# Own keys and values of the sample group in one masked matmul per group

**Profiler page.** The page is one execution under the profiler, slowest core; times in us unless marked ns, Lnnn a source line. Parts: engine busy times, 40 slices in busy tenths (PEclk is TensorE's granted clock), DMA queues, the critical chain, the costliest instruction groups (busy, mean ns, idle before and its releaser), DMA issues.

```text
span 2726.0 us, 47005 instructions; the slowest of 8 cores (2689.7 to 2726.0 us)
## 1 busy us (share of the span) xinstructions
PE 2507.6 (92%) x14560; PEld 1216.0 (45%) x14560; DVE 1834.7 (67%) x3255; ACT 1581.4 (58%) x2682; POOL 697.4 (26%) x1266
## 2 busy tenths in 40 slices
PE   6589999999979999989999999969997999999897
PEld 3255544544435554544444444435443444444343
DVE  3834787748774578754888468854885748874891
ACT  4744557655674454755558455764565745594551
POOL 1401562113231166201322123211231113221130
PEclk9789999999989999989999999989998999999898
DMA  7678788999879878789988999899999999889795
GB/s 160 104 139 159 135 160 136 196 172 167 133 121 201 161 135 154 137 193 190 161 152 166 179 202 155 134 193 178 174 155 175 187 200 165 150 151 192 144 153 139
DMA packets 148882, 440.08 MB, mean 161 GB/s; under 512 B 30368, under 2 KB 48672, under 8 KB 148256
## 3 DMA queue, kind: packets, MB, share of 16 engines
q0 software_dynamic: 103968, 335.65, 74.8%
q1 hardware_dynamic: 44672, 101.42, 12.9%
HBM read 734.18 MB, written 46.56 MB: 286 GB/s over the span
## 4 chain that ended last, share of the span: by engine, by line
PE 71%; DMA 10%; ACT 5%; issue 5%; DVE 5%; POOL 3%; SPq 1%; DVEq 0%; ACTq 0%; POOLq 0%
PE ps L619 66%; DMA wslot<-wdn_r 3%; DMA xin<-xp 2%; DMA biasp<-nbias 2%; PE ps L635 2%; DMA wslot<-wup_r 1%; POOL cvs L1601 1%; ACT Sb L1133 1%; PE ps L763 1%; POOL tmps L1599 1%; ACT L900 1%; DMA xin<-xspill 1%; PE ps L811 1%; DMA wslot<-win_r 1%; DMA biass<-biass 1%
## 5 line engine op out<-in xcount | busy, mean ns | idle before, releaser
L619 PE MATMUL ps<-h,wslot 128*128 128x512 bf16 x6272 | 1442.2, 384 | 33.0 <-DMA wslot<-win_r 13.2
L619 PEld LDWEIGHTS ps<-h,wslot 128*128 128x128 bf16 x6272 | 605.6, 99 | 743.2 <-issue 75.9
L1281 DVE SCALAR_TENSOR_TENSOR cvr<-ps,smalls,cvr 128x512 f32<-128x512 f32 x1024 | 700.2, 746 | 137.3 <-ACT cvr L1015 136.0
L1015 ACT ACTIVATE cvr<-ps,smalls 128x512 f32<-128x512 f32 x512 | 395.8, 780 | 271.8 <-PE ps L619 268.9
L619 PE MATMUL ps<-A,wslot 128*128 128x512 bf16 x2048 | 464.2, 385 | 35.9 <-DMA wslot<-wdn_r 27.1
L619 PEld LDWEIGHTS ps<-A,wslot 128*128 128x128 bf16 x2048 | 201.3, 99 | 284.6 <-issue 59.9
L1505 POOL DMA_DIRECT2D wslot<-wup_r x256 | 139.6, 548 | 556.4 <-PE ps L619 544.5
L1233 DVE TENSOR_TENSOR mbuf<-mbuf,rstd 128x512 f32<-128x512 f32 x128 | 82.6, 688 | 144.5 <-ACT rstd L928 144.5
L1176 ACT ACTIVATE sgt<-ps 128x512 f32<-128x512 f32 x128 | 75.7, 595 | 175.7 <-PE ps L619 172.7
L1293 DVE TENSOR_TENSOR A<-cvr 128x1024 bf16<-128x1024 f32 x128 | 168.7, 1319 | 11.0 <-ACT cvr L1026 11.0
L912 ACT ACTIVATE sq<-ps 128x512 bf16<-128x512 f32 x128 | 76.1, 595 | 149.9 <-PE ps L619 149.7
(11 more groups left out here) (163 smaller groups left out, 2699.6 us busy)
## 6 DMA issues: line engine op xcount, KB each, us to landing
wslot<-wup_r POOLq DMA_DIRECT2D x256, 512.0 KB, 10.1
wslot<-win_r POOLq DMA_DIRECT2D x144, 512.0 KB, 13.4
wslot<-wdn_r POOLq DMA_DIRECT2D x128, 512.0 KB, 8.5
xspill<-mbuf SPq DMA_DIRECT2D x48, 512.0 KB, 8.8
xin<-xspill SPq DMA_DIRECT2D x48, 512.0 KB, 12.6
xin<-xp SPq DMA_DIRECT2D x32, 512.0 KB, 13.2
wslot<-wlo_r POOLq DMA_DIRECT2D x32, 512.0 KB, 10.1
wslot<-wao_r POOLq DMA_DIRECT2D x32, 512.0 KB, 9.6
```

The costliest lines, as they stand in the source:

```text
L619: r = e.matmul(out(t), lhs(k), rhs(k), start=(k == 0), stop=(k == nk - 1))
L1015: e.activation(out=cvr[:, r, vg, 0:TP], in_=t[:, :], func=AF.Identity, scale=taps(l, 2, jj), bias=tapb(l, jj)).then_inc(cv_ok.tick(s, j, v ...
L1281: x = e.scalar_tensor_tensor(out=o, in0=t[:, :], scalar=taps(l, k, jj), in1=o, op0=ALU.mult, op1=ALU.add)
```

**Old kernel.**

- time, median of 3 runs: 2734.87 us (2727.81 to 2762.95)
- profiled execution: span 2726.0 us, slowest of 8 cores (2689.7 to 2726.0)
- TensorE matmul busy: 2507.6 us, 92%
- VectorE busy: 1834.7 us, 67%
- ScalarE busy: 1581.4 us, 58%
- GpSimd busy: 697.4 us, 26%
- DMA: 440.08 MB, mean 161 GB/s
- chain that ended last: TensorE 71%, DMA 10%, ScalarE 5%, issue 5%, VectorE 5%, GpSimd 3%

**Task.**

```python
kk = jnp.concatenate([k_cache.astype(k.dtype), k], axis=1)
vv = jnp.concatenate([v_cache.astype(v.dtype), v], axis=1)
d = (jnp.arange(T)[:, None] + WINDOW) - jnp.arange(WINDOW + T)[None, :]
valid = ((d >= 0) & (d < WINDOW))[None]
attn = _band_attention(q[:, None], kk[:, None], vv[:, None], d, valid, sink, rel_bias)
...
s = jnp.where(valid[None, :, None, None], s + bias, -jnp.inf)
sk = sink.astype(jnp.float32).reshape(1, 1, N_KV, G, 1, 1)
m = jnp.maximum(jnp.max(s, axis=-1, keepdims=True), sk)
p = jnp.exp(s - m)
p = p / (jnp.sum(p, axis=-1, keepdims=True) + jnp.exp(sk - m))
o = jnp.einsum('bnkgqs,bnskd->bnqkgd', p.astype(vb.dtype), vb)
```

**Modification.** The 4 new keys and values of all 16 samples (64 rows) are handled together, and a mask in the bias table keeps a query to its own sample. Scores get 64 columns more from one matmul per group, straight from `qTs` and `ksn`; the output gets one 64-row matmul per group of 128 columns, and then eight 128-row matmuls of 16 columns that add to it. The new values stay on the chip in `vsn`. The bias table grows from 2x132 to 4x192 values per partition, lives in memory that other stages also use, and is loaded and negated once in each layer, not once at the start.

```diff
-    biass_d = din("biass", [128, 2 * 132])
+    biass_d = din("biass", [128, 4 * 192])
...
-    biass = keep("biass", [128, 2, 132])
+    vsn = keep("vsn", [64, 256], BF16)
...
-    kTs = mk("kTs", [128, 2 * NB, 132], BF16, R1)
-    Vs = mk("Vs", [128, NB, 256], BF16, R1 + 8448)
-    Vn4 = mk("Vn4", [4, NB, 256], BF16, R1 + 16640)
+    kTs = mk("kTs", [128, 2 * NB, 128], BF16, R1)
+    Vs = mk("Vs", [128, NB, 256], BF16, R1 + 8192)
+    biass = mk("biass", [128, 4, 192], F32, R1 + 16384)
...
         if w == 8:
-            return 132, ((0, 128), (128, 4))
+            return 192, ((0, 128), (128, 64))
...
                         pe.wait_ge(kc_in.at(s))
-                        pe.wait_ge(ksn_ok.at(s))
+                        pe.wait_ge(banks.emptied("ks", s))
                         pe.wait_ge(qpad_ok.at(s))
                         for b in range(8):
-                            r = e.matmul(t[:, c0:c0 + nk], qpad[:, i * 8 + b, :], kTs[:, i * 8 + b, :], start=(b == 0), stop=(b == 7))
+                            e.matmul(t[:, c0:c0 + 128], qpad[:, i * 8 + b, :], kTs[:, i * 8 + b, :], start=(b == 0), stop=(b == 7))
+                        r = e.matmul(t[:, c0 + 128:c0 + 192], qTs[:, i // 2, i % 2 * 8:i % 2 * 8 + 8, :].rearrange("p b c -> p (b c)"),
+                                     ksn[:, i // 2, :, :].rearrange("p t b -> p (t b)"), start=True, stop=True)
...
                 pe.wait_ge(cv_in.at(s))
-                pe.wait_ge(vnew_in.at(s))
+                pe.wait_ge(banks.emptied("kvs", s))
...
+                    kvh = i // 2
+                    e.matmul(t[:, i * 128:(i + 1) * 128], vsn[:, kvh * 128:(kvh + 1) * 128], pt[0:NS, i * 2 + 1, :], start=True, stop=False)
                     for u in range(i * 8, i * 8 + 8):
-                        kvh, b = divmod(u, NB)
-                        for v, rows in enumerate((128, 4)):
-                            vap = (Vs, Vn4)[v][:, b, kvh * 128:(kvh + 1) * 128]
-                            r = e.matmul(t[:, u * 16:(u + 1) * 16], vap, pt[0:rows, i * 2 + v, (u % 8) * 16:(u % 8 + 1) * 16],
-                                         start=(v == 0), stop=(v == 1))
+                        r = e.matmul(t[:, u * 16:(u + 1) * 16], Vs[:, u % NB, kvh * 128:(kvh + 1) * 128],
+                                     pt[:, i * 2, (u % 8) * 16:(u % 8 + 1) * 16], start=False, stop=(u == i * 8 + 7))
...
-                e.copy(out=kvnew[:], in_=t[0:NS, :]).then_inc(banks.done("kvs", s), 1)
+                e.copy(out=kvnew[:], in_=t[0:NS, :])
+                e.copy(out=vsn[:], in_=t[0:NS, 256:512]).then_inc(banks.done("kvs", s), 1)
...
-                e.copy(out=to[0:4, :, 1, :], in_=halves[0:4, :, 1, :]).then_inc(banks.done("T", n), 1)
+                e.copy(out=to[0:NS, :, 1, :], in_=halves[0:NS, :, 1, :]).then_inc(banks.done("T", n), 1)
...
+            if w == 8:
+                dve.wait_ge(bs_in.at(s))
+                e.tensor_scalar(biass[:], biass[:], -1.0, None, ALU.mult).then_inc(bs_ok.tick(s), 1)
...
-                    bias, sk = biass[:, i // 2, :], sinks[l][:, 8 + i // 2:9 + i // 2]
+                    dve.wait_ge(bs_ok.at(s))
+                    bias, sk = biass[:, i, :], sinks[l][:, 8 + i // 2:9 + i // 2]
...
-            e.tensor_scalar(biass[:], biass[:], -1.0, None, ALU.mult)
...
-            pool.wait_ge(knew_out.at(s))
-            e.dma_start(out=Vn4[:], in_=o_sv[l][:, 124:128, :].rearrange("b t d -> t b d")).then_inc(vnew_in.tick(s), 16)
-            pool.wait_ge(banks.emptied("ks", s))
-            for v in range(2):
-                r = e.tensor_copy(out=kTs[:, v * NB:(v + 1) * NB, 128:132], in_=ksn[:, v, :, :].rearrange("p t b -> p b t"))
-            r.then_inc(ksn_ok.tick(s), 1)
...
+        def sc(s, part):
+            if part == 0:
+                sp.wait_ge(lro_ok.at(s, 3))
+                e.dma_start(out=biass[:].rearrange("p h k -> p (h k)"), in_=biass_d).then_inc(bs_in.tick(s), 16)
...
-            e.dma_start(out=sinks[l][:], in_=sinks_d[l]).then_inc(const_in.tick(), 16)
-        e.dma_start(out=biass[:].rearrange("p h k -> p (h k)"), in_=biass_d).then_inc(const_in.tick("small"), 16)
+            e.dma_start(out=sinks[l][:], in_=sinks_d[l]).then_inc(const_in.tick(*(("small",) if l else ())), 16)
```

More of the change, by code:

```diff
@@ L450, in program @@
     cv_in = sg.sig("cv_in", 16)
-    vnew_in = sg.sig("vnew_in", 16)
+    bs_in = sg.sig("bs_in", 16)
+    bs_ok = sg.sig("bs_ok")
     sf_in = [sg.sig("sf_in%d" % i, 16) for i in range(2)]
@@ L488, in program @@
     lros_ok = sg.sig("lros_ok")
-    ksn_ok = sg.sig("ksn_ok")
     sink_ok = sg.sig("sink_ok")
@@ L1643, in sc @@
             if part < 2:
-                e.dma_start(out=kTs[:, v * NB:(v + 1) * NB, 0:128], in_=ckT[l][:, v * NB:(v + 1) * NB, :]).then_inc(kc_in.tick(s), 16)
+                e.dma_start(out=kTs[:, v * NB:(v + 1) * NB, :], in_=ckT[l][:, v * NB:(v + 1) * NB, :]).then_inc(kc_in.tick(s), 16)
             else:
@@ L1812, in upend @@
                 e.dma_start(out=o_pf[l], in_=pfst[:].rearrange("p j v k -> p (j v k)")).then_inc(pf_out.tick(l), 16)
-        do = {"il": il, "cache": cache, "out": out, "down": down, "nst": nst, "n1": n1, "ats": ats, "kvv": kvv, "skv": skv, "xrh": xrh, "lscan": lscan, "up": up, "usc": usc,
-              "upend": upend}
+        do = {"il": il, "cache": cache, "out": out, "down": down, "nst": nst, "n1": n1, "ats": ats, "kvv": kvv, "sc": sc, "skv": skv, "xrh": xrh, "lscan": lscan, "up": up,
+              "usc": usc,              "upend": upend}
         e.dma_start(out=xs[:].rearrange("p c n -> p (c n)"), in_=xs_d).then_inc(xs_in.tick(), 16)
@@ L1934 @@
     js = np.arange(132)[None, :]
+    col = np.arange(64)
     ds = tt + 128 - js
@@ L1938 @@
     bs = np.where(vs[:, :, None], gs, np.float32(NEG))
-    biass = np.zeros((128, 2, 132), np.float32)
-    for kv in range(2):
+    biass = np.zeros((128, 4, 192), np.float32)
+    for i in range(4):
         for r in range(0, 128, 4):
-            biass[r:r + 4, kv, :] = bs[:, :, kv * 4 + r // 4 % 4]
-    biass = f32(biass).reshape(128, 2 * 132)
+            hb = bs[:, :, i // 2 * 4 + r // 4 % 4]
+            biass[r:r + 4, i, 0:128] = hb[:, 0:128]
+            own = col % NB == i % 2 * 8 + r // 16
+            biass[r:r + 4, i, 128:192] = np.where(own[None, :], hb[:, 128 + col // NB], np.float32(NEG))
+    biass = f32(biass).reshape(128, 4 * 192)
     ident = np.eye(128, dtype=np.float32)
```

**After the run.** The kernel after takes 2729.71 us in the median of 19 runs, the kernel before 2737.2 us beside it. Both medians include runs in which the cores of a die ran at a lower clock, so every ratio in this document leaves those out.

What follows compares the result with a forecast made beforehand. The prediction took TensorE to set the time in the samples' attention stretch of each layer: -10.8 us there over two layers, -1 at the start, +1 for bias loads and related work, +1 for weight waits, -10 in all: 2724 us, between 2712 and 2736.

Steps and rivals of the forecast that it cites:

- the sum: Terms added over two layers: -10.8 us net on TensorE, -1 start, +1 bias transfers and related work, +1 weight waits: -10.
- the alternation of weight shapes on TensorE: Sample output matmuls: alternating 128-row and 4-row weights, not the count, cost the time; gain about 5.5 us per layer.
- The count: Alternative reading of the sample output matmuls: 28 fewer at 0.117 us give -3.3 us per layer, -6.4 in all.
- The estimate of the stage: Sample output: 32 matmuls at 0.03 to 0.06 us plus 4 switches at about 0.15, 1.6 to 2.5 us against 7.5.
- the start, -1 us: Kernel start: VectorE waits 21.6 us for the samples' bias, now loaded later; a weight transfer ends TensorE's wait, so -1 us.
- the larger bias load, +1 us: Two 393 KB bias transfers replace one of 135 KB, about 2.5 us each if unhidden; +1 us with off-path extra work.
- strongest way to a slower kernel: Larger bias transfers push back weights and the prompt's loads while weight waits swallow the saved TensorE time, giving 2741 us.
- the second part: Of the strongest way to a slower kernel: larger bias transfers push back the prompt's loads, besides the weights.
- The later weight waits, +1 us: Later waits for weights on TensorE take back some of the gain, counted as +1 us.

**Why the prediction was right, and where it was wrong.**

The prediction was 2724 us within 2712 to 2736, 10 us less than before, and "within 2%" at 0.98. Measured were 2729.71 us and a ratio to the kernel before of 0.9958 (interval 0.9945 to 0.9971), 11.5 us less. The direction, the size and the main mechanism held. That 10 and 11.5 lie so close is in part luck: the gain on TensorE was 15.5 us where the sum had 10.8, and about half of it was taken back by a cost that the sum had at 1 us.

- **Main cause: the alternation of weight shapes on TensorE, and the prediction had it.** It read from the trace that 64 matmuls of 16 columns passed at 0.117 us each while full weights with 64 columns passed at 0.029, and put that on 128-row and 4-row weights taking turns. The kernel before with nothing changed but the order (eight 128-row matmuls, then eight 4-row ones) ran the same 64 matmuls in 2.30 us instead of 7.5, and took 0.9947 of the time. With the 128-row and 64-row weights taking turns again in the kernel after, the stage went from 1.73 to 7.64 us and the ratio from 0.9976 to 1.0032, or by 15 us. Staggered so that no matmul adds onto what the last one wrote, and in one accumulation group, but still alternating, the pitch stayed at 0.11 us. Each turn costs about 0.09 us (0.117 - 0.029). Transposes whose weights alternate in columns alone, all of 128 rows and from one tile, are slow too, 0.154 us against 0.056; so it isn't only the rows that count.
- **Missed: the clock behind the stage.** The prediction ended its sum with the stage, though the rows it was read from have eight big matmuls right behind it in 3.57 us, where they take 1.89 at the full clock. On core 1 the granted clock fell from 2.4 to 1.2 GHz after 4 us of alternating matmuls, and the next two groups of eight took 5.3 us instead of 3.4 in the mean of the cores and in each layer. Before, these two groups were slow in all 16 cases (8 cores, 2 layers); after, in none; with the order alone changed, in 2, both on core 5. That is 3.9 us in the two layers, so TensorE's gain is 15.5 us, not 11.6. With the alternation put back the same two terms add up to 15.8 us, and the time rose by 15.3.
- **The count would have been the wrong reading.** By it, 28 fewer matmuls per layer would have given 6.4 us in all; the stage alone gave 11.6 us.
- **The estimate of the stage was near.** Forecast 1.6 to 2.5 us per layer, measured 1.73. Switches were put at 0.15 us each; the 64-row matmul of 128 columns shows 0.16 us until the next start, columns included. The eight transposes that alternate cost 1.33 us against 1.23, as forecast no less than before.
- **Step that failed: the start, -1 us.** The prediction counted 1 us because VectorE waited 21.6 us at the start for the samples' bias. In the first pair of profiles the first projection did start earlier, 22.2 against 23.2 us in the median. But with a load of the old size put back at the start of the kernel after it began at 22.0 us, as without, and the two variants of the kernel before, with their load in the old place, began at 22.2 and 22.1 us too. What ends TensorE's wait there is a weight transfer, before and after; the term doesn't show.
- **Term mis-sized: the larger bias load, +1 us.** It was priced by its bytes, 2.5 us at the mean rate, and cost about 8. With the load in front of them, three issues on the sync queue of one core took 6.3, 9.1 and 3.1 us (1.4, 6.5 and 0.3 before), the prompt's next tile went out 17.8 instead of 10.3 us after the same point, the wait for it rose from 5.2 to 13.5 us in the mean of the cores, and TensorE reached the first layer's sample output at 183.9 instead of 175.6 us (means of four profiles with the load there against three without). The kernel with the rest of the change but the alternation kept was 0.32%, 9 us, slower than before. With the load issued behind the tile, TensorE was there at 176.0 us and the ratio was 0.9945. The prediction had this as its strongest way to a slower kernel, bias transfers that push back the weights and the prompt's loads; the second part was at work, and only the gain on TensorE outweighed it.
- **The later weight waits, +1 us, can't be told from noise.** TensorE's waits for weight transfers over the whole span are 33.5 us before and 35.9 us after in the mean of the cores, but also 36.0 us in the kernel before with the order alone changed.
- **The sum, and what stays open.** 11.6 us of stage and 3.9 us of clock less 8.3 us of added wait are 7.2 us; the kernel after measured 6.6 us less than before on a second chip (0.0024 x 2730; interval 1 to 12) and 11.5 us (8 to 15) in the 19 runs. Moving the bias load took the mean loss in the first layer away, but not on every core: four cores waited for the tile as long as ever (11.6 to 14.4 us), the other four not at all, and why isn't known. The move gave only 5 to 8 us in all, as the load then came late in the second layer and held TensorE up by 5.1 us in the mean. The appended keys also went, and with them 8080 DMA packets (148882 - 140802); what that is worth was not tried by itself.

The Trainium skill, TensorEngine Tiling (Array Packing), Key Properties, says that "Changing tiling mode (not just tile) drains the TensorE". If weights of fewer rows or columns are run as another mode than full ones, which no run here shows, the rows agree: a cost at each turn of about 0.09 us, whatever the order of the sums, and none within a run of one size. The Trainium skill, TensorE: Matmul & The Clock Gate, LDWEIGHTS, says that the load of weights takes as long for 32 rows as for 128. The trace nearly agrees, a mean of 91 ns for 4 rows and 96 for 128 in the kernel before with the order alone changed, so the loads' own time doesn't explain the pitch.

**What to carry to other kernels.**

Look at the pitch of small matmuls (start to start), not at their length: where it is several times that of full ones, see whether neighbours differ in rows or columns of their weights, and sort them by size first. That is an edit of the order, with no new tables, and here it brought 0.5% alone. Read the granted clock behind such a stretch as well: a quarter of the gain lay there. Before a load is added in a busy stage, see what is issued behind it on the same queue and which wait hangs on that, and do so for each layer: here its place among the issues cost more than its bytes, and the place that freed the first layer was too late in the second.

**What the runs showed of the hardware.**

- Alternating weights of 128 and 4 rows, or 128 and 64, by turns cost about 0.09 us at each matmul (0.117 against 0.029 us); at the full clock, at the head of the stage, the pitch is 0.11 us already. Eight matmuls of 16 columns and one size pass in 0.28 us, also when all have 4 rows.
- Weights of 128 rows whose columns alternate cost about as much: transposes of 128 and 4 columns by turns take 0.154 us each, of 128 and 64 columns 0.166, of 128 throughout 0.056.
- TensorE was busy without a gap by the profile (2.00 us in each window of 2.00), and its granted clock still fell from 2.4 to 1.2 GHz in the run of 16-column alternating matmuls. With the same matmuls in sorted order it stayed up on seven cores of eight.
- An issue of the same kind of transfer (`biasp`) on the sync queue took 0.33 us at one point and 6.47 us before and 9.12 us after a few issues later. The next issue started only when it had ended (145.40 behind 136.12 + 9.12), so everything behind it was late as well.
- In two of the eight profiles one core of each two neighbours waited for the prompt tile in the first layer's stage and the other hardly did (before: 7.7, 9.3, 7.0 and 8.3 us on cores 1, 3, 5 and 7, under 2 us on the others; with the bias load issued later: 11.6 to 14.4 us on cores 0, 2, 4 and 6, none on the others). In the other profiles the cores were less clearly parted.
